# A gated block's sample rows packed into 128 partitions, n times query on DVE, and keys weighed ahead of a split

## The chip, the cores and the metric

The kernel runs on all 8 cores of one Trainium2 chip. The cores do not talk to each other. The time of a run is that of the slowest core, in microseconds (us) on the device. The engines of a core are TensorE (PE in the rows; PEld is its weight load), VectorE (DVE), ScalarE (ACT), GpSimd (POOL) and SyncE (SP), which here issues most of the DMAs.

## What is computed

It is one inference step of an encoder with two layers over fp32 data of width 1024: 1024 prompt tokens, and 8 running streams with 16 new tokens each (the sample). Both share the weights. Layer 0 mixes tokens with an mLSTM, layer 1 with a gated MLP over chunks of 128 tokens, and a SwiGLU follows each. The parts that the change touches, from the reference:

```python
# mLSTM, per head; C and n are the state, w_inter the decay to each token
num = jnp.einsum('bhts,bhsv->bhtv', s, v) + w_inter[..., None] * jnp.einsum('bhvd,bhtd->bhtv', C, q)
den = jnp.sum(s, axis=-1) + w_inter * jnp.einsum('bhd,bhtd->bht', n, q)
h = num / jnp.maximum(jnp.abs(den), jnp.exp(-m_t))[..., None]
...
# gated MLP: 2048 columns of u and of v, four groups of 512
uv = jax.nn.gelu(xn @ w_in)
u, v = jnp.split(uv, 2, axis=-1)
v = layernorm(v, g_v)
mix = jnp.tril(w_s[:, :L, :L])
sv = jnp.einsum('gts,bcsgd->bctgd', mix, vg) + b_s[:, :L].T[None, None, :, :, None]
out = (u * sv.reshape(B, S, MLP_INNER)) @ w_out
```

The normalised rows v of the sample (16 x 2048 per stream) are an output too.

## The kernel before

Each core computes 128 prompt tokens of its own and one stream of 16 sample tokens, so its activations have 144 columns (OWN = 128, TOK = 144), with features on the partitions: `full[:, k, :]` is feature tile k of 8. For the mLSTM state a core also works through the 7 chunks of prior tokens. Weights come in units of 512 KB, eight tiles of 128x128; `dense` (L483) multiplies one unit with `full`, and `project` (L516) does so for the projections back to width 1024. An fp32 matmul shows in the profile as two instructions with one weight load each, so a unit is 16 of them.

Every engine has one stream of instructions in an order written out by hand, with semaphores between the engines. SP issues the unit loads in order into ten slots (`raw`), each as soon as the unit ten places back is used. Stores and smaller loads stand ahead of a given load in the same queue (the `..._AT` constants).

**mLSTM.** The keys of the prior chunks are multiplied on DVE by their weights (`weigh_keys`, L1308) and split into an upper part (ACT, `upper_keys`) and a lower part (DVE, `rest_keys`, L1313). The tiles of prior tokens are split in the same way (`upper` on ACT, L918; `rest` on DVE, L1164; `ahead` does it up to a given number). TensorE then runs seven chunks of 24 matmuls of 512 columns (L693). Ahead of this stands the last output gate, which waits until DVE has copied gate columns out of PSUM (`cols_ok`, L1323 and L1324). After the chunks come two value units, the sums of the weighted keys over tokens (L779, `bank[2]`), the own state of head 0 (`own_state(0)`, L720), and the denominators: the weights `pm` summed over their partitions by a matmul with ones (L788, L792 for the sample), and n times the query `qw` added by four matmuls each (L790 and L795), for which n is spread over 128 columns (`n_own`, `n_smp` L1347). The chain of DVE's `den` (L1416) waits for them.

**Gated block.** For the 16 tiles of v and then the 16 of u TensorE does one unit each; DVE scales by `rinv` (`normal`, L1499), ACT applies GELU (`gelu`, L1117). After every fourth tile of v, `turn_v` transposes 128 prompt tokens (L853) and the 16 sample tokens (L854) of four tiles; DVE copies and takes statistics, ACT copies the sample's rows into `v1s`, which has 16 rows filled and the rest cleared by POOL. During the units of u the norm is finished (root on ACT L1136, `v1` normalised by DVE L1544, `v1s` L1547). From u's unit 8 on (MIX_AFTER) each unit is followed by `mix(j)`: for two tiles one matmul with the prompt's `v1` (128 columns, L878) and one with the sample's `v1s` (16 columns, L879) as weights. DVE adds the bias and multiplies with u (`gated_tiles`, L1524 and L1529), and the output projection (M_BOUT) takes the product.

## Time and profile before

| | us |
|---|---|
| median of 3 runs | 563.62 (563.55 to 564.24) |
| the profiled execution | 564.23 |
| its span, slowest core (core 6) | 562.4 |
| spans of the other cores | 559.9 to 561.6 |
| mean granted TensorE clock, by core | 0.993 to 0.997 |
| DVE busy, share of the span | 33% |
| ACT busy, share of the span | 23% |

The span goes from a core's first instruction to its last; the time of the execution also holds what lies around it. Busy shares are averages over all stages; a matmul's end is modelled, so that starts are the safer reading.

### The profile page before, as it was taken

How to read it: one execution, taken by the hardware profiler on the slowest of the kernel's cores; microseconds unless marked ns; L12 is line 12 of the kernel's file. 1: busy time of each engine (PE TensorE's matmuls, PEld its weight loads, DVE VectorE, ACT ScalarE, POOL GpSimd, SP SyncE). 2: the span in 40 equal slices, each digit the busy share in tenths (PEclk: the TensorE clock that was granted, in tenths of full speed). 3: DMA queues.
4: the chain of work that ended last, by engine and by line, in shares of the span. 5: the costliest groups of instructions: out<-in, count | busy, mean ns of one | idle time of the engine just before them, and what ended most of it. 6: DMA issues, size and time to landing. Idle time of an engine off the chain costs nothing.

```text
span 562.4 us, 10105 instructions; the slowest of 8 cores (559.9 to 562.4 us)
## 1 busy us (share of the span) xinstructions
PE 552.1 (98%) x4329; PEld 539.4 (96%) x4329; DVE 187.4 (33%) x497; ACT 132.1 (23%) x281; POOL 3.6 (1%) x8
## 2 busy tenths in 40 slices
PE   8999999999999999999999999999999999999994
PEld 7999998889999999999999999999999999999994
DVE  3653138655536421212111232444224212111113
ACT  5665426263521200000000132311002000000001
POOL 0000000000000100000000000000000000000000
PEclk8999999999999999999999999999999999999998
DMA  8979579412332799989888788785688888888821
GB/s 224 302 213 318 183 210 288 145 37 75 115 112 75 261 272 299 314 289 263 295 269 277 263 254 258 222 261 185 195 300 265 285 266 273 263 266 274 272 86 42
DMA packets 37092, 127.48 MB, mean 227 GB/s; under 512 B 4372, under 2 KB 6552, under 8 KB 37016
## 3 DMA queue, kind: packets, MB, share of 16 engines
q1 hardware_dynamic: 36464, 125.62, 70.9%
q10 hardware_dynamic: 584, 1.22, 0.9%
q8 instruction: 34, 0.56, 0.4%
q14 instruction: 10, 0.08, 0.1%
HBM read 125.04 MB, written 1.78 MB: 226 GB/s over the span
## 4 chain that ended last, share of the span: by engine, by line
PE 96%; DVE 1%; DMA 1%; ACT 1%; SPq 0%; issue 0%; DVEq 0%; ACTq 0%
PE bank L483 47%; PE bank L516 24%; PE bank L693 7%; PE bank L553 6%; PE bank L493 2%; PE bank L720 2%; PE bank L593 1%; DMA raw<-w_keys 1%; PE bank L582 1%; PE bank L878 1%; PE bank L770 1%; PE bank L594 0%; PE bank L760 0%; PE bank L748 0%; PE bank L560 0%; PE bank L879 0%
## 5 line engine op out<-in xcount | busy, mean ns | idle before, releaser
L483 PE MATMUL bank<-full,raw 128*128 128x144 f32 x2144 | 268.3, 287 | 0.8 <-DVE cols_s L1324 0.8
L483 PEld LDWEIGHTS bank<-full,raw 128*128 128x128 f32 x2144 | 264.3, 190 | 1.4 <-DVE cols_s L1324 1.1
L516 PE MATMUL bank<-hid,raw 128*128 128x144 f32 x704 | 86.6, 286 | 0.0
L516 PEld LDWEIGHTS bank<-hid,raw 128*128 128x128 f32 x704 | 86.4, 190 | 0.0
L1478 DVE TENSOR_TENSOR summed<-bank,rinv 128x144 f32<-128x144 f32 x44 | 13.5, 307 | 131.2 <-PE bank L483 131.1
L1109 ACT ACTIVATE sg<-summed 128x144 f32<-128x144 f32 x44 | 14.2, 323 | 148.8 <-DVE summed L1479 148.8
L1455 DVE TENSOR_TENSOR xT<-xT,bank 128x144 f32<-128x144 f32 x32 | 9.7, 304 | 104.7 <-PE bank L516 104.7
L1097 ACT ACTIVATE sq<-xT 128x144 f32<-128x144 f32 x32 | 10.3, 323 | 125.4 <-DVE xT L1455 125.4
L1164 DVE TENSOR_TENSOR lo<-raw,hi 128x1024 fp32r<-128x1024 f32 x21 | 25.3, 1219 | 26.1 <-ACT hi L918 26.1
L516 PE MATMUL bank<-gated,raw 128*128 128x144 f32 x256 | 31.6, 286 | 0.0
L516 PEld LDWEIGHTS bank<-gated,raw 128*128 128x128 f32 x256 | 31.4, 190 | 0.0
L1499 DVE TENSOR_TENSOR summed<-bank,rinv 128x144 f32<-128x144 f32 x32 | 9.6, 302 | 41.5 <-PE bank L483 41.1
L918 ACT ACTIVATE hi<-raw 128x1024 fp32r<-128x1024 f32 x21 | 21.7, 1048 | 4.1 <-PE bank L693 4.0
L693 PE MATMUL bank<-kw_hi,lo 128*128 128x512 f32 x56 | 22.3, 399 | 0.0
L693 PE MATMUL bank<-kw_lo,hi 128*128 128x512 f32 x56 | 22.1, 394 | 0.0
L693 PE MATMUL bank<-kw_hi,hi 128*128 128x512 f32 x56 | 22.1, 394 | 0.0
L516 PEld LDWEIGHTS bank<-hv,raw 128*128 128x128 f32 x128 | 15.9, 190 | 0.4 <-DVE c_smp L1405 0.4
L516 PE MATMUL bank<-hv,raw 128*128 128x144 f32 x128 | 16.1, 287 | 0.0
L1471 DVE TENSOR_TENSOR hid<-sg,summed 128x144 f32<-128x144 f32 x44 | 13.1, 298 | 0.3 <-ACT sg L1109 0.3
L693 PEld LDWEIGHTS bank<-kw_lo,hi 128*128 128x128 f32 x56 | 10.5, 188 | 2.7
L1479 DVE TENSOR_TENSOR summed<-bank,rinv 128x144 f32<-128x144 f32 x44 | 13.1, 297 | 0.0
L693 PEld LDWEIGHTS bank<-kw_hi,hi 128*128 128x128 f32 x56 | 10.5, 188 | 2.4
(248 smaller groups left out, 512.1 us busy)
## 6 DMA issues: line engine op xcount, KB each, us to landing
raw<-units SPq DMA_DIRECT2D x208, 512.0 KB, 4.8
xp<-prior_x SPq DMA_DIRECT2D x7, 512.0 KB, 6.7
raw<-prior_x SPq DMA_DIRECT2D x7, 512.0 KB, 4.8
raw<-prior_t SPq DMA_DIRECT2D x6, 512.0 KB, 8.8
raw<-w_keys SPq DMA_DIRECT2D x3, 520.0 KB, 8.5
rows<-rows_d ACTq DMA_DIRECT2D x1, 864.0 KB, 9.7
xT<-own SPq DMA_DIRECT2D x4, 144.0 KB, 7.6
raw<-w_keys SPq DMA_DIRECT2D x2, 260.0 KB, 5.5
```

The source lines that it names most:

```text
L483: ins = pe.matmul(out, raw_piece(m)[:, k, :], x[:, k, :], start=(k == 0), stop=(k == KD - 1))
L493: ins = pe.matmul(bank[b][:, 0:TOK], raw_piece(m)[:, k, :], x[:, k, :], start=(k == 0), stop=(k == KD - 1))
L516: ins = pe.matmul(bank[b][:, 0:TOK], raw_piece(m)[:, t % KD, :], x[:, k, :], start=(k == 0), stop=(k == nk - 1))
L553: ins = pe.matmul(bank[key_bank(c, j)][:, 0:HALF], x[:, s, k, :], w[:, k, j, :], start=(k == 0 and n == 0), stop=(k == KD - 1 and n == 2))
L693: ins = pe.matmul(bank[d][:, :], x[:, s, d, :], w[:, r, :, :].rearrange("p j n -> p (j n)"), start=(c == 0 and n == 0), stop=(c == NPRI - ...
L720: ins = pe.matmul(bank[h % 2][:, 0:DV], x[:, k, h * DK:(h + 1) * DK], w[:, at:at + 2, k, :], start=(k == 0 and n == 0), stop=(k == KD - 1 ...
L918: act.activation(hi[:, j % SPLIT, :, :], raw_piece(m), ACT.Copy).then_inc(hi_ok, 1)
L1109: act.activation(sg[:, f % 2, :], summed[:, f % 2, 0, :], ACT.Silu).then_inc(g_silu, 1)
L1164: dve.tensor_tensor(lo[:, slot, :, :], raw_piece(m), hi[:, slot, :, :].bitcast(F32), ALU.subtract)\
L1471: dve.tensor_tensor(hid[:, f, :], sg[:, f % 2, :], summed[:, f % 2, 1, :], ALU.mult).then_inc(hid_ok, 1)
L1478: dve.tensor_tensor(summed[:, f % 2, 0, :], bank[PAIR[f % 3][0]][:, 0:TOK], rinv[:, :], ALU.mult)
L1479: dve.tensor_tensor(summed[:, f % 2, 1, :], bank[PAIR[f % 3][1]][:, 0:TOK], rinv[:, :], ALU.mult)\
```

## The change

- **Packed sample values.** The 16 sample columns of eight tiles of v are copied side by side (`pack`) and transposed in one piece, twice (`turn_rows`): partition 16 i + t then holds token t of tile i, in two halves of 128 columns. Mean and variance are taken over each partition's 256 values and then over the eight partitions of a token by a matmul with `same_tok`. The mixing weights are laid out as a block-diagonal matrix (`mixr`), and two matmuls mix all 16 tiles. The gain comes through two transposes instead of a DMA. The root of ACT moves from tile 2 to tile 5 of u, the normalising from tiles 4 and 5 to tile 6. The rows are stored by eight DMAs.
- **n times query on DVE.** `dn = qw * n + pm` per head, and one matmul with ones for it. The sums for n are taken with one column of ones.
- **Keys.** The weights of chunks 0 to 3 are applied, and the gate columns copied, ahead of the split of the next tile of prior tokens (`ahead(N_WK + NPRI)`).

The diff is cut to its core. Left out are the declarations of tiles and semaphores, the clearing of `v1s` on POOL, and the gain's load. `same_tok` is 1/8 where two partitions have the same token, and 0 elsewhere.

```diff
-                if m == LOAD_GAIN_AT:
-                    sync.dma_start(gv[:, :], v_gain.to_broadcast([DEC_S, INNER])).then_inc(gv_loaded, 16)
-                if m == STORE_ROWS_AT:
+                if STORE_ROWS_AT <= m < STORE_ROWS_AT + 8:
+                    t = m - STORE_ROWS_AT
                     sync.wait_ge(rows_ok, 1)
-                    sync.dma_start(v_rows, gv[:, :]).then_inc(stored, 16)
+                    sync.dma_start(v_rows.rearrange("t (s i f) -> i t s f", s=2, i=8)[t],
+                                   vrow[DEC_S * t:DEC_S * (t + 1), :, :]).then_inc(stored, 16)
...
             for h in range(H):
-                ins = pe.matmul(bank[2][:, h * P:(h + 1) * P], key_sum[:, h * DK:(h + 1) * DK], ones[:, :], start=True,
-                                stop=True)
+                ins = pe.matmul(bank[2][:, h:h + 1], key_sum[:, h * DK:(h + 1) * DK], ones[:, 0:1], start=True, stop=True)
             ins.then_inc(n_mm, 1)
...
-            pe.wait_ge(n_ok, 1)
-            pe.wait_ge(n_smp_ok, 1)
+            pe.wait_ge(dn_ok, H)
             pe.wait_ge(qw_ok, 1)
             pe.wait_ge(p_ok, 2)
-            pe.matmul(bank[3][:, :], ones[:, :], pm[:, :, :].rearrange("p h t -> p (h t)"), start=True, stop=False)
-            for h in range(H):
-                pe.matmul(bank[3][:, h * OWN:(h + 1) * OWN], n_own[:, h, :], qw[:, h, 0:OWN], start=False,
-                          stop=(h == H - 1))
-            pe.matmul(bank[4][:, 0:H * DEC_S], ones[:, :], pm_s[:, :, :].rearrange("p h t -> p (h t)"),
-                      start=True, stop=False)
-            for h in range(H):
-                ins = pe.matmul(bank[4][:, h * DEC_S:(h + 1) * DEC_S], n_smp[:, h, :], qw[:, h, OWN:TOK], start=False,
-                                stop=(h == H - 1))
+            pe.matmul(bank[3][:, :], ones[:, :], dn[:, :, 0:OWN], start=True, stop=True)
+            pe.wait_ge(dn_smp_ok, H)
+            ins = pe.matmul(bank[4][:, 0:H * DEC_S], ones[:, :], dn[:, :, OWN:TOK], start=True, stop=True)
             ins.then_inc(den_mm, 1)
...
-                    pe.wait_ge(bvt_act, g)
                 for i in range(4):
-                    pe.transpose(bank[2][:, i * P:(i + 1) * P], v1T[:, 4 * g + i, 0:OWN], ident)
-                    ins = pe.transpose(bank[3][0:DEC_S, i * P:(i + 1) * P], v1T[:, 4 * g + i, OWN:TOK], ident)
+                    ins = pe.transpose(bank[2][:, i * P:(i + 1) * P], v1T[:, 4 * g + i, 0:OWN], ident)
                 ins.then_inc(bvt_tr, 1)
+            def turn_rows(half):
+                pe.wait_ge(packed, half + 1)
+                if half == 0:
+                    pe.wait_ge(rep_ok, 1)
+                else:
+                    pe.wait_ge(rtr_ok, 1)
+                pe.transpose(bank[3][:, half * P:(half + 1) * P], v1c[:, half, :, :].rearrange("p i t -> p (i t)"), ident)\
+                    .then_inc(rtr_mm, 1)
...
+                if f == 3:
+                    pe.wait_ge(mixw_ok, 1)
+                    pe.wait_ge(block_ok, 1)
+                    pe.matmul(bank[3][:, 0:G_B * DEC_S], same_tok[0:DEC_S, :, :].rearrange("p i t -> p (i t)"),
+                              mixw[0:DEC_S, :, 0:DEC_S], start=True, stop=True).then_inc(rep_mm, 1)
                 if f % 4 == 1 and f > 4:
                     turn_v(f // 4 - 1)
+                if f == 10:
+                    turn_rows(0)
...
                 if j == 0:
-                    pe.wait_ge(ln_ok, 2)
-                    pe.wait_ge(mixw_ok, 1)
-                    pe.wait_ge(rms_ok, 3)
+                    pe.wait_ge(ln_ok, 1)
+                if MIX[j % len(MIX)] == 3 and j < len(MIX):
+                    pe.wait_ge(rmix_ok, 1)
+                if MIX[j % len(MIX)] == 4 and j < len(MIX):
+                    pe.wait_ge(rows_ok, 1)
                 if j >= len(MIX):
...
                 for i in range(2):
-                    f, at = 2 * j + i, i * TOK
-                    g = f // FPG
-                    pe.matmul(b[:, at:at + OWN], v1[:, f * P:(f + 1) * P], mixw[:, g, :], start=True, stop=True)
-                    ins = pe.matmul(b[:, at + OWN:at + TOK], v1s[:, f * P:(f + 1) * P], mixw[:, g, 0:DEC_S],
+                    f = 2 * j + i
+                    ins = pe.matmul(b[:, i * OWN:(i + 1) * OWN], v1[:, f * P:(f + 1) * P], mixw[:, f // FPG, :],
                                     start=True, stop=True)
...
                     turn_v(G_B - 1)
+                    turn_rows(1)
+                if f == 4:
+                    pe.wait_ge(rstat, 1)
+                    pe.matmul(bank[3][:, 256:257], same_tok[:, :, :].rearrange("p i t -> p (i t)"), mean_r[:, 0:1],
+                              start=True, stop=True).then_inc(rmean_mm, 1)
+                if f == 5:
+                    pe.wait_ge(rms_ok, 3)
+                    for half in range(2):
+                        ins = pe.transpose(bank[4][:, half * P:(half + 1) * P],
+                                           gain_r[:, half, :, :].rearrange("p i t -> p (i t)"), ident)
+                    ins.then_inc(gain_mm, 1)
+                    pe.wait_ge(rdev, 1)
+                    pe.matmul(bank[3][:, 257:258], same_tok[:, :, :].rearrange("p i t -> p (i t)"), mean_r[:, 3:4],
+                              start=True, stop=True).then_inc(rvar_mm, 1)
+                if f == 8:
+                    pe.wait_ge(rln_ok, 1)
+                    for half in range(2):
+                        ins = pe.matmul(bank[3][:, half * P:(half + 1) * P], v1r[:, half, :],
+                                        mixr[:, half, :, :].rearrange("p i t -> p (i t)"), start=True, stop=True)
+                    ins.then_inc(rmix_mm, 1)
                 if f >= MIX_AFTER:
...
-                    act.wait_ge(v1s_zero, 1)
-                act.activation(v1s[0:DEC_S, g * GW:(g + 1) * GW], bank[3][0:DEC_S, :], ACT.Copy).then_inc(bvt_act, 1)
+            def turned_rows(half):
+                act.wait_ge(rtr_mm, half + 1)
+                act.activation(v1r[:, half, :], bank[3][:, half * P:(half + 1) * P], ACT.Copy).then_inc(rtr_ok, 1)
...
                 gelu(f, v1T, bv_norm, bv_act)
-                if f % 4 == 1 and f > 4:
-                    turned_v(f // 4 - 1)
+                if f == 10:
+                    turned_rows(0)
...
                 if f == 1:
-                    turned_v(G_B - 1)
-                if f == 2:
+                    turned_rows(1)
+                if f == 5:
                     act.wait_ge(ln_var, 1)
                     act.activation(ln_r[:, 0, 0:1], mv[:, 0, 1:2], ACT.Sqrt, bias=eps_t[:, :])
-                    act.activation(ln_r[0:DEC_S, 1, 0:1], mv[0:DEC_S, 1, 1:2], ACT.Sqrt, bias=eps_t[0:DEC_S, :])\
-                        .then_inc(ln_root, 1)
+                    act.wait_ge(rvar_mm, 1)
+                    act.activation(ln_r[:, 1, 0:1], bank[3][:, 257:258], ACT.Sqrt, bias=eps_t[:, :]).then_inc(ln_root, 1)
...
-            weigh_keys(0)
-            weigh_keys(1)
-            ahead(N_WK + NPRI)
-            for c in range(2, 4):
+            for c in range(4):
                 weigh_keys(c)
...
                 .then_inc(cols_ok, 1)
+            ahead(N_WK + NPRI)
             rest_keys(0)
...
-                if c == 0:
-                    dve.wait_ge(state_loaded, 16)
-                    for h in range(H):
-                        ins = dve.tensor_scalar(n_smp[:, h, :], ones[:, :], c_smp[:, h, DV:VE], None, ALU.mult)
-                    ins.then_inc(n_smp_ok, 1)
                 if c == 2:
...
                     dve.tensor_tensor(pm_s[0:DEC_S, :, :], pm_s[0:DEC_S, :, :], sc_s[:, :, :], ALU.mult).then_inc(p_ok, 1)
+                if c == 5:
+                    dve.wait_ge(state_loaded, 16)
+                    dve.wait_ge(qw_ok, 1)
+                    dve.wait_ge(p_ok, 2)
+                    for h in range(H):
+                        dve.scalar_tensor_tensor(dn[:, h, OWN:TOK], qw[:, h, OWN:TOK], c_smp[:, h, DV:VE], pm_s[:, h, :],
+                                                 ALU.mult, ALU.add).then_inc(dn_smp_ok, 1)
                 if c == 1:
...
             dve.wait_ge(n_mm, 1)
-            dve.tensor_copy(c_own[:, :, DV], bank[2][:, :].rearrange("p (h t) -> p h t", h=H)[:, :, 0])
-            dve.tensor_copy(n_own[:, :, :].rearrange("p h t -> p (h t)"), bank[2][:, :]).then_inc(n_ok, 1)
+            dve.tensor_copy(c_own[:, :, DV], bank[2][:, 0:H]).then_inc(n_ok, 1)
+            dve.wait_ge(n_ok, 1)
+            for h in range(H):
+                dve.scalar_tensor_tensor(dn[:, h, 0:OWN], qw[:, h, 0:OWN], c_own[:, h, DV:VE], pm[:, h, :], ALU.mult,
+                                         ALU.add).then_inc(dn_ok, 1)
             state_part(0)
...
+            dve.tensor_reduce(tok_at[:, :], ident.rearrange("p (i t) -> p t i", i=8), AX.X, ALU.add)
+            link(dve.tensor_reduce(tile_at[:, :], ident.rearrange("p (i t) -> p i t", i=8), AX.X, ALU.add))
+            dve.tensor_scalar(same_tok[:, :, :], over(tok_at[:, :], 8), 1.0 / 8, None, ALU.mult)
+            dve.tensor_copy(gain_r[:, :, :, :].rearrange("p s i t -> p (s i) t"), along(gain[:, G_V:G_V + NF], DEC_S))\
+                .then_inc(block_ok, 1)
             def normal(f, m0, acts, done):
...
                 dve.tensor_copy(v1[:, g * GW:(g + 1) * GW], bank[2][:, :]).then_inc(bvt_dve, 1)
-                dve.wait_ge(bvt_act, g + 1)
-                dve.bn_stats(stat[0:DEC_S, 1, g, :], v1s[0:DEC_S, g * GW:(g + 1) * GW])
                 dve.wait_ge(bvt_dve, g + 1)
-                return dve.bn_stats(stat[:, 0, g, :], v1[:, g * GW:(g + 1) * GW])
+                return dve.bn_stats(stat[:, g, :], v1[:, g * GW:(g + 1) * GW])
+            def pack(half):
+                dve.wait_ge(bv_act, 8 * half + 8)
+                dve.tensor_copy(v1c[:, half, :, :], v1T[:, 8 * half:8 * half + 8, OWN:TOK]).then_inc(packed, 1)
...
                 normal(f, M_BV, bv_act, bv_norm)
+                if f == 4:
+                    dve.wait_ge(rep_mm, 1)
+                    for half in range(2):
+                        for g in range(2):
+                            ins = dve.scalar_tensor_tensor(
+                                mixr[:, half, 4 * g:4 * g + 4, :],
+                                over(bank[3][:, (2 * half + g) * DEC_S:(2 * half + g + 1) * DEC_S], 4), 8.0,
+                                along(tile_at[:, 4 * g:4 * g + 4], DEC_S), ALU.mult, ALU.mult)
+                    ins.then_inc(rep_ok, 1)
+                if f == 9:
+                    pack(0)
                 if f % 4 == 2 and f > 4:
...
                 dve.wait_ge(mix_mm, j + 1)
-                if j >= 1:
-                    dve.wait_ge(gated_ok, j)
                 for i in range(2):
                     f = 2 * j + i
-                    ins = dve.scalar_tensor_tensor(sv[:, i, :], bank[MIX[j % len(MIX)]][:, i * TOK:(i + 1) * TOK],
-                                                   gain[:, G_V + f:G_V + f + 1], mbias[:, f // FPG, :], ALU.mult, ALU.add)
+                    ins = dve.scalar_tensor_tensor(sv[:, f, 0:OWN], bank[MIX[j % len(MIX)]][:, i * OWN:(i + 1) * OWN],
+                                                   gain[:, G_V + f:G_V + f + 1], mbias[:, f // FPG, 0:OWN], ALU.mult,
+                                                   ALU.add)
                 ins.then_inc(mix_ok, 1)
...
                 dve.wait_ge(bu_act, 2 * j + 2)
-                dve.tensor_tensor(gated[:, 2 * j:2 * j + 2, :], sv[:, :, :], u1[:, 2 * j:2 * j + 2, :], ALU.mult)\
+                if j == 0:
+                    dve.wait_ge(rmix_ok, 1)
+                dve.tensor_tensor(gated[:, 2 * j:2 * j + 2, :], sv[:, 2 * j:2 * j + 2, :], u1[:, 2 * j:2 * j + 2, :], ALU.mult)\
                     .then_inc(gated_ok, 1)
...
                 normal(f, M_BU, bu_act, bu_norm)
+                if f == 0:
+                    pack(1)
                 if f == 2:
                     link(turned_v(G_B - 1))
-                    dve.bn_aggr(mv[:, 0, :], stat[:, 0, :, :].rearrange("p g s -> p (g s)"))
-                    dve.bn_aggr(mv[0:DEC_S, 1, :], stat[0:DEC_S, 1, :, :].rearrange("p g s -> p (g s)"))\
-                        .then_inc(ln_var, 1)
+                    dve.bn_aggr(mv[:, 0, :], stat[:, :, :].rearrange("p g s -> p (g s)")).then_inc(ln_var, 1)
+                    dve.wait_ge(rtr_ok, 2)
+                    link(dve.bn_stats(stat_r[:, :], v1r[:, :, :].rearrange("p s f -> p (s f)")))
+                    dve.bn_aggr(mean_r[:, 0:2], stat_r[:, :]).then_inc(rstat, 1)
                 if f == 4:
+                    dve.wait_ge(rstat, 1)
+                    dve.wait_ge(rmean_mm, 1)
+                    dve.tensor_copy(mv[:, 1, 0:1], bank[3][:, 256:257])
+                    link(dve.tensor_tensor(mean_r[:, 2:3], mean_r[:, 0:1], bank[3][:, 256:257], ALU.subtract))
+                    dve.scalar_tensor_tensor(mean_r[:, 3:4], mean_r[:, 2:3], mean_r[:, 2:3], mean_r[:, 1:2], ALU.mult, ALU.add)\
+                        .then_inc(rdev, 1)
+                if f == 6:
                     dve.wait_ge(ln_var, 1)
                     dve.wait_ge(ln_root, 1)
-                    dve.reciprocal(ln_r[:, 0, 1:2], ln_r[:, 0, 0:1])
-                    link(dve.reciprocal(ln_r[0:DEC_S, 1, 1:2], ln_r[0:DEC_S, 1, 0:1]))
+                    link(dve.reciprocal(ln_r[:, :, 1:2], ln_r[:, :, 0:1]))
                     dve.tensor_scalar(v1[:, :], v1[:, :], mv[:, 0, 0:1], ln_r[:, 0, 1:2], ALU.subtract, ALU.mult)\
                         .then_inc(ln_ok, 1)
-                if f == 5:
-                    dve.tensor_scalar(v1s[0:DEC_S, :], v1s[0:DEC_S, :], mv[0:DEC_S, 1, 0:1], ln_r[0:DEC_S, 1, 1:2], ALU.subtract,
-                                      ALU.mult).then_inc(ln_ok, 1)
+                    dve.tensor_scalar(v1r[:, :, :], v1r[:, :, :], mv[:, 1, 0:1], ln_r[:, 1, 1:2], ALU.subtract, ALU.mult)\
+                        .then_inc(rln_ok, 1)
+                if f == 7:
+                    dve.wait_ge(rln_ok, 1)
+                    dve.wait_ge(gain_mm, 1)
+                    dve.tensor_tensor(vrow[:, :, :].rearrange("p s f -> p (s f)"), v1r[:, :, :].rearrange("p s f -> p (s f)"),
+                                      bank[4][:, 0:2 * P], ALU.mult).then_inc(rows_ok, 1)
+                if f == MIX_AFTER:
+                    dve.wait_ge(rmix_mm, 1)
+                    link(dve.tensor_tensor(sv[:, :, OWN:TOK], bank[3][:, 0:2 * P].rearrange("p (f t) -> p f t", f=NF),
+                                           along(gain[:, G_V:G_V + NF], DEC_S), ALU.mult))
+                    for g in range(G_B):
+                        smp = sv[:, FPG * g:FPG * (g + 1), OWN:TOK]
+                        ins = dve.tensor_tensor(smp, smp, over(mbias[:, g, OWN:TOK], FPG), ALU.add)
+                    ins.then_inc(rmix_ok, 1)
                 if f > MIX_AFTER:
...
             add_residual(2, M_BOUT, NF, G_FFN + KD)
-            dve.wait_ge(ln_ok, 2)
-            dve.wait_ge(gv_loaded, 16)
-            dve.tensor_tensor(gv[:, :], gv[:, :], v1s[0:DEC_S, :], ALU.mult).then_inc(rows_ok, 1)
```

## Rows read from the trace of the kernel before

**Rows 1.** Page, busy time: engine, busy us (share of the span), instructions.
```profile
PE 552.1 (98%) x4329; PEld 539.4 (96%) x4329; DVE 187.4 (33%) x497; ACT 132.1 (23%) x281; POOL 3.6 (1%) x8
```

**Rows 2.** Windows: stretch, length, busy us by engine, granted clock, DMA share, GB/s.
```profile
194.00:277.00 83.00, 83.00 (x680) 83.00 (x679) 16.38 (x64) 8.45 (x23) 1.81 (x1) 1.00 0.93 285
```

**Rows 3.** Waits of SP's queue: who waited for whom, us, times, longest.
```profile
SPq L407 <- PE bank L483: 225.4, 126, 11.9
```

**Rows 4.** DMA issues: count, KB each, median us to landing.
```profile
raw<-units SPq DMA_DIRECT2D x208, 512.0 KB, 4.8
```

**Rows 5.** Chain that ended last, gated block: start us, length us, what.
```profile
341.61 7.84 PE bank L483 x64
350.32 7.84 PE bank L483 x64
...
372.76 0.22 PE bank L878 x2
372.98 0.13 PE bank L879 x2
373.11 0.32 PE bank L878 x2
373.43 0.13 PE bank L879 x2
...
393.53 31.46 PE bank L516 x256
```

**Rows 6.** Chain that ended last, n sums and denominators.
```profile
133.09 0.89 PE bank L779 x8
...
136.84 0.86 PE bank L788 x2
137.69 0.89 PE bank L790 x8
138.59 0.17 PE bank L792 x2
138.75 0.85 PE bank L795 x8
```

**Rows 7.** Chain that ended last, small matmuls between units.
```profile
72.78 0.30 PE bank L653 x8
...
75.34 1.96 PE bank L483 x16
77.30 0.31 PE bank L661 x2
77.61 6.09 PE bank L483 x48
```

**Rows 8.** Timeline around the key transposes: start, length, instruction, idle time before.
```profile
83.79 0.16 PE L668 MATMUL bank<-const,wsrow 4*16 4x4 f32 x1
...
84.99 1.23 DVE L1164 TENSOR_TENSOR lo<-raw,hi 128x1024 fp32r<-128x1024 f32 x1 [3.92 <-ACT hi L918]
...
86.71 0.27 PE L676 MATMUL bank<-const,kT 128*16 128x128 f32 x1
...
87.75 2.23 PE L483 MATMUL bank<-full,raw 128*128 128x144 f32 x16 [0.77 <-DVE cols_s L1324]
```

**Rows 9.** Timelines of ACT and DVE, norm of v.
```profile
361.38 0.32 ACT L1117 ACTIVATE u<-summed 128x144 f32<-128x144 f32 x1 [1.72 <-DVE summed L1499]
361.72 1.28 ACT L1136 ACT_TABLE_LOAD   x1
...
365.42 1.35 DVE L1544 TENSOR_SCALAR v<-v,mv,ln_r 128x2048 f32<-128x2048 f32 x1
```

**Rows 10.** Timeline of DVE ahead of the gated block.
```profile
324.70 1.05 DVE L1190 RECIPROCAL rinv<-rms 128x144 f32<-128x144 f32 x1 [2.68 <-ACT rms L952]
```

**Rows 11.** Timeline of DVE in the key loop.
```profile
98.11 0.87 DVE L1347 TENSOR_SCALAR n_smp<-ones,c_smp 128x128 f32<-128x128 f32 x4
...
124.77 1.22 DVE L1164 TENSOR_TENSOR lo<-raw,hi 128x1024 fp32r<-128x1024 f32 x1 [2.15 <-ACT hi L918]
```

More of the change, by code:

```diff
@@ L100 @@
 LOAD_BIAS_AT = M_GU0 + RAW + 34
-LOAD_GAIN_AT = M_BU
 STORE_ROWS_AT = M_GU1 + RAW + 8
@@ L198, in build @@
         gain = const[:, C_GAIN:C_GAIN + N_GAIN]
-        n_own = sq[:, :, :].rearrange("p k t -> p (k t)")[:, QK_W:QK_W + H * P].rearrange("p (h t) -> p h t", h=H)
         key_sum = sq[:, :, :].rearrange("p k t -> p (k t)")[:, 0:QK_W]
@@ L251, in build @@
                 den = pa("den", [P, H, TOK], sub)
+            with ExitStack() as sub:
+                dn = pa("dn", [P, H, TOK], sub)
             pa("hold_sc", [P, H * TOK])
@@ L254, in build @@
             fac = pa("fac", [P, H, TOK])
-            n_smp = pa("n_smp", [P, H, P])
             zp = pa("zp", [P, 2, NPRI, H])
@@ L285, in build @@
             sg = sb("sg", [P, 2, TOK], part)
-            v1s = sb("v1s", [P, INNER], part)
+            v1r = sb("v1r", [P, 2, P], part)
+            vrow = sb("vrow", [P, 2, P], part)
+            v1c = sb("v1c", [P, 2, 8, DEC_S], part)
+            mixr = sb("mixr", [P, 2, 8, DEC_S], part)
+            same_tok = sb("same_tok", [P, 8, DEC_S], part)
+            tok_at = sb("tok_at", [P, DEC_S], part)
+            tile_at = sb("tile_at", [P, 8], part)
+            gain_r = sb("gain_r", [P, 2, 8, DEC_S], part)
             mixw = sb("mixw", [P, G_B, P], part)
             mbias = sb("mbias", [P, G_B, TOK], part)
-            gv = sb("gv", [DEC_S, INNER], part)
-            stat = sb("stat", [P, 2, G_B, 6], part)
+            stat = sb("stat", [P, G_B, 6], part)
+            stat_r = sb("stat_r", [P, 6], part)
+            mean_r = sb("mean_r", [P, 4], part)
             mv = sb("mv", [P, 2, 2], part)
             ln_r = sb("ln_r", [P, 2, 2], part)
-            sv = sb("sv", [P, 2, TOK], part)
+            sv = sb("sv", [P, NF, TOK], part)
             v1 = sb("v1", [P, INNER], part)
@@ L309, in build @@
         used = sem("used")
-        mix_loaded, bias_loaded, gv_loaded, stored = (
-            sem(x) for x in ("mix_loaded", "bias_loaded", "gv_loaded", "stored"))
+        mix_loaded, bias_loaded, stored = (sem(x) for x in ("mix_loaded", "bias_loaded", "stored"))
         consts_ok = sem("consts_ok")
@@ L332, in build @@
             sem(x) for x in ("s_mm", "s_ok", "d_arg", "d_exp", "p_ok", "qw_ok", "kt_tr", "kt_ok"))
-        kx_mm, kx_act, kx_dve, n_sum, n_mm, n_ok, n_smp_ok, den_mm, den_ok = (
-            sem(x) for x in ("kx_mm", "kx_act", "kx_dve", "n_sum", "n_mm", "n_ok", "n_smp_ok", "den_mm", "den_ok"))
+        kx_mm, kx_act, kx_dve, n_sum, n_mm, n_ok, dn_smp_ok, dn_ok, den_mm, den_ok = (
+            sem(x) for x in ("kx_mm", "kx_act", "kx_dve", "n_sum", "n_mm", "n_ok", "dn_smp_ok", "dn_ok", "den_mm", "den_ok"))
         v_ok, c_mm, c_dve, vt_tr, vt_ok = (sem(x) for x in ("v_ok", "c_mm", "c_dve", "vt_tr", "vt_ok"))
@@ L340, in build @@
         gu_norm, g_silu, hid_ok = (sem(x) for x in ("gu_norm", "g_silu", "hid_ok"))
-        bv_norm, bv_act, bvt_tr, bvt_dve, bvt_act = (
-            sem(x) for x in ("bv_norm", "bv_act", "bvt_tr", "bvt_dve", "bvt_act"))
+        bv_norm, bv_act, bvt_tr, bvt_dve = (
+            sem(x) for x in ("bv_norm", "bv_act", "bvt_tr", "bvt_dve"))
         ln_var, ln_root, ln_ok, rows_ok = (sem(x) for x in ("ln_var", "ln_root", "ln_ok", "rows_ok"))
+        block_ok, rep_mm, rep_ok, rtr_mm, rtr_ok, rstat, rmean_mm, rdev, rvar_mm, rln_ok, rmix_mm, rmix_ok, gain_mm, packed = (
+            sem(x) for x in ("block_ok", "rep_mm", "rep_ok", "rtr_mm", "rtr_ok", "rstat", "rmean_mm", "rdev", "rvar_mm",
+                             "rln_ok", "rmix_mm", "rmix_ok", "gain_mm", "packed"))
         bu_norm, bu_act, mix_mm, mix_ok, mixw_ok, gated_ok = (
@@ L347, in build @@
         y_ok = sem("y_ok")
-        smp_zero, v_zero, v1s_zero = (
-            sem(x) for x in ("smp_zero", "v_zero", "v1s_zero"))
+        smp_zero, v_zero = (
+            sem(x) for x in ("smp_zero", "v_zero"))
         rows_d = nc.dram_tensor("rows_d", [H, 3, TOK], F32, kind="Internal").ap()
@@ L453, in _ @@
                 sync.dma_start(y_out[:, k:k + 2, :], full[:, k:k + 2, :]).then_inc(stored, 16)
-            sync.wait_ge(stored, 16 * (4 + KD // 2))
+            sync.wait_ge(stored, 16 * (3 + 8 + KD // 2))
         @block.gpsimd
@@ L466, in _ @@
             nc.gpsimd.memset(v_smp[:, :, :], 0.0).then_inc(v_zero, 1)
-            pool.wait_ge(cn_ok, 2 * H)
-            pool.wait_ge(used, M_GU0 + 1)
-            nc.gpsimd.memset(v1s[:, :], 0.0).then_inc(v1s_zero, 1)
         @block.tensor
```

3 lines of the change are left out of this document (removed).

## The prediction

> **What bounds the kernel now.** I read the page first. TensorE shows work in 98% of the span [rows 1], but busy time alone proves little, since matmuls are pipelined, so the next view is the chain that ended last: nearly all of it is TensorE going from one matmul to the next. The windows then show a granted clock of 1.00 of full speed (the 2.4 GHz level) in the long feed-forward stretch, with the DMA engines 93% busy there [rows 2]. That share could mean that the weights' supply is the bound. The waits of the SP queue say no: it waits for TensorE to free a slot, 126 times and 225 us in one group alone [rows 3]. A load lands 4.8 us after its issue [rows 4], and ten slots of one unit each are ahead of TensorE; a unit (16 passes over 144 columns) lasts 1.96 us [rows 7]. A load may thus take some 19 us before TensorE waits. So the time is the sum of TensorE's passes plus its few gaps, and an edit is worth what it takes out of that sum. DVE and ACT matter only where TensorE waits for them.
>
> **The unit of price.** An fp32 matmul is two passes, each with a weight load; a transpose is one. In the denominators, eight passes of 128 columns take 0.89 us and eight of only 16 columns take 0.85 [rows 6]. Both are 0.11 us a pass: with 128 stationary columns, a narrow matmul costs what its weight load costs. In the column block (16 stationary columns) eight passes take 0.30, or 0.037 each [rows 7].
>
> **1. Transposing v (less TensorE).** From one piece of four units to the next, 350.32 - 341.61 = 8.71 us pass, of which the units are 7.84 [rows 5]: 0.87 for eight transposes, 0.11 each. The four turns lose four transposes each, those of 16 tokens: 16 x 0.11 = 1.74 us off. The two packed ones add 2 x 0.11 = 0.22.
>
> **2. Mixing (less TensorE).** From the first mixing matmul at 372.76 to the output projection at 393.53 are 20.77 us with seven units inside, 13.72 us; 7.05 / 8 = 0.88 us for one mix of eight passes [rows 5]. The pieces 0.22, 0.13, 0.32, 0.13 show that the narrow pair is not cheap, because it makes the wide pair behind it late. Half the passes go: 8 x 0.44 = 3.53 us off. The two packed matmuls against the block-diagonal matrix add four passes, 0.44.
>
> **3. What the packed form adds on TensorE.** The mean and the variance over the eight partitions of a token are one-column matmuls, two passes each, 0.22 + 0.22. Two gain transposes are 0.22. The replicated mixing weights use 16 stationary rows. The nearest case is the matmul with four rows: 0.31 us for itself, and the 48 passes behind it take 6.09 instead of 5.88 [rows 7], together 0.52. The other end is the plain 0.22. The case has the same shape of load (few rows, 128 columns), so I take 0.5. The sum of what is added: 0.22 + 0.44 + 0.44 + 0.22 + 0.5 = 1.82 us, with 1.2 (all narrow passes at 0.037, the 16-row matmul at 0.22: 0.22 + 0.44 + 0.15 + 0.22 + 0.22) and 2.3 (0.1 of exposed load at each of five lone places) as ends.
>
> **4. Denominators.** n times q is now added to the weights on DVE ahead of one matmul with ones, so eight wide and eight narrow passes go: 0.89 + 0.85 = 1.74 us off; the matmuls of 512 and 64 columns stay [rows 6]. What is new is TensorE's wait for DVE. It is covered by the first own-state matmuls, 136.84 - 133.98 = 2.86 us [rows 6]. In that time DVE copies four columns, waits for itself and does four 128x128 operations. Four of that size took 0.87 us [rows 11]; with two operands from memory, 1.3; with copy and handoffs 1.8. About 1 us is left, and were the cover gone this would be a stall of 1.8. The sample's part (four operations over 16 columns) goes into the key loop, where DVE idled 2.15 us for ACT [rows 11], and four larger ones leave that loop.
>
> **5. n sums of one column instead of 128.** Eight passes, 0.89 us now [rows 6]. By the price of a 128-column load they still cost 0.88: I take zero. The other end is 8 x 0.037 = 0.30, that is 0.59 off. The 512-column copy on DVE that goes lay under the own state.
> The Trainium skill (TensorE: Matmul & The Clock Gate, Back-to-back issue gap) gives in its table for the isolated gap about 60 cycles for 1 to 64 columns against 134 for 128. By that alone the n sums would halve, some 0.4 us off, as an estimate from the page; rows 6 speak against it, where 16 columns cost as much as 128.
>
> **6. Keys weighed ahead of the split.** TensorE's last key transpose starts at 86.71, 0.11 us for it, but the next unit starts at 87.75: a gap of 0.93 us [rows 8]. It waits for the two gate columns that DVE copies only after a split that ran 84.99 to 86.22, and two weighings behind it. The trace gives this split's start as held by ACT's upper half. With the four weighings ahead, in time in which DVE idled, the columns are copied at about 84.3, after their transposes (83.79) end, and the gap closes: 0.9 off. Next late could be the first weighed keys' lower half. The split ends at 86.2 as before, the lower half (512 columns, half the split's 1.23) at 86.9, and TensorE needs it at 86.82 + 1.96 = 88.8. The remaining weighings and two key copies lie under the first key chunk.
>
> **7. The new chain of the norm.** It is the only long one. Unit f=5 of u ends; DVE scales (0.3), ACT does GELU (0.32), loads the root's table (1.28), takes two roots of one column (at most 0.3 each); DVE inverts (0.2), normalises v (1.35) and then the packed rows (256 columns, 0.3) [rows 9]: 4.4 us, 4.6 with handoffs. TensorE meanwhile has units 6 to 8 and the four passes in between, 5.88 + 0.44 = 6.3. Cover left: 1.7 us. The earlier handoffs are shorter: the packed mean is ready some 3.0 us after unit 2 (copy, two statistics, two aggregates, at the split's price per column with 0.1 for each start), and two units give 3.9; the deviation some 1.2 us after unit 4, against 1.96. The four set-up operations (two reduces and two copies of at most 256 columns; a split of 1024 columns takes 1.23 [rows 8]) need 1.7 us at most in DVE's idle 2.68 us ahead of the inverse [rows 10]. The five operations that finish the sample's mix, 1.4 us, stand under unit 9. The row product and its wait for the gain leave DVE after the projection, which was covered.
>
> **8. Stores.** The single store of 128 KB becomes eight of 16 KB, each ahead of a load in SP's queue. SP waits for TensorE 225.4 / 126 = 1.8 us each time [rows 3], so the loads behind them are not late. The gain load is gone. POOL's clearing of the sample's v was off the path. I cost this at nothing; a load would have to be held for over ten microseconds to count.
>
> **Sum.** 1.74 + 3.53 + 1.74 + 0.9 - 1.82 = 6.1 us off. The profiled execution took 564.23 us, its span 562.4, so it becomes 558.1, and its span 556.3. It stood 0.6 above the median of 563.62, so the forecast is 563.62 - 6.1 = 557.5 us. Its own range, from the ends of 3, a gap of 0.77 instead of 0.93, and passes at 0.105 to 0.115, is 556.8 to 558.3.
>
> **Rivals.**
> *Narrow passes are really cheap* (0.10). If one column makes a pass of 0.037, the n sums give 0.59 and mean and variance 4 x 0.073 = 0.29 more: 556.6 us. The 16-column row speaks against it; no row has one column with 128 stationary ones.
> *A new wait eats part* (0.16). The likeliest place is TensorE ahead of the packed mix after unit 8, or the variance after unit 5, where ACT and DVE hand over four times. Each would cost what it exceeds its cover by (1.7 and about 0.8 us); with 1 to 2 us lost, 558.5 to 559.6. It is what I trust least, as several prices of tiny operations are estimates from larger rows.
> *Supply is the bound after all* (0.03). With the DMA engines at 93% [rows 2], TensorE's earlier finish would be given back in the next feed-forward stretch: within 0.2% of 563.6. Rows 3 and 4 speak against it.
> *Slower* (0.03). It is one mechanism: the norm's chain through ACT. The root of v now waits in ACT's queue behind the variance matmul, with all later GELUs behind it; if TensorE waits there for DVE, DVE for ACT, and ACT for a table, the stall must pass the cover by more than 6.1 + 1.1 us to be a loss by over 0.2%. That is a chain of 6.3 + 7.2 = 13.5 us where I count 4.6: at 15 us, 557.5 + 15 - 6.3 = 566.2 us.
> The forecast itself: 0.68. Faster by over 0.2% (1.1 us, about what a measurement of this kernel tells from no change) holds 0.94, within it 0.03, slower 0.03. The range takes the forecast, the cheap passes and most of the wait: 556.3 to 559.4.
>
> **What would show it.** TensorE's instructions fall by 16 + 32 + 16 and rise by 2 + 4 + 2 + 2 + 2 + 2, so 50 net of 4329. The mixing stretch should step by 2.40 us a unit instead of 2.85, a turn by 0.44 instead of 0.87. The denominators should be two groups with 1.0 us together, and the n sums again 0.9. There should be no gap at the unit behind the key transposes. Wrong would be: a wait on TensorE for DVE in the gated block or ahead of the denominators; n sums at 0.3; an idle TensorE with a DMA as releaser.

## The result

The changed kernel takes 557.76 us (median of 4 runs, 557.60 to 557.85) against 563.59 before: 5.8 us less, a ratio of 0.9896 with a 95% interval of 0.9880 to 0.9911. The forecast was 557.5. The profiled execution took 557.76 us with a span of 556.0. In every run of two experiments below (the replicating matmul nine times) some cores ran at a lower clock, so their times are not used, and their rows come from the die whose clock stayed up.

The page after the change, busy time by engine, to be read beside [rows 1]:

```profile
PE 546.1 (98%) x4279; PEld 534.1 (96%) x4279; DVE 186.6 (34%) x514; ACT 130.0 (23%) x279; POOL 1.8 (0%) x7
```

TensorE lost 50 instructions and 6.0 us of busy time, and is still busy for 98%. The chain that ended last (start, length, what) shows where, first around the keys, the n sums and the denominators:

```profile
27.01 34.46 PE bank L559 x288
...
86.83 0.11 PE bank L681
...
87.04 1.96 PE bank L489 x16
89.01 39.21 PE bank L699 x168
...
132.13 0.79 PE bank L785 x8
132.92 2.96 PE bank L726 x24
135.88 0.86 PE bank L792 x2
136.73 0.17 PE bank L794 x2
136.90 2.02 PE bank L489 x16
```

In the kernel before, the chain has these two pieces for the last prior keys and the key chunks:

```profile
26.95 34.46 PE bank L553 x288
...
89.98 39.20 PE bank L693 x168
```

The unit behind the key transposes now follows them at once (the last transpose, 0.11 us on L682, stands between 86.83 and 87.04), where [rows 8] had a gap. The key chunks (L699) begin 62.00 us after the last prior keys (L559) begin, which was 63.03: 1.03 off. From the start of the n sums to the next unit of values are 4.77 us, against 6.52 (from 133.09 in [rows 6] to 139.61): 1.75 off. The n sums and the 24 matmuls behind them take 0.79 + 2.96 = 3.75 together, before 3.75 too (136.84 - 133.09).

Then the gated block, in the same view, to be read beside [rows 5]:

```profile
317.27 3.92 PE bank L499 x32
...
325.35 0.36 PE bank L872 x2
325.71 4.12 PE bank L489 x32
329.83 0.44 PE bank L850 x4
...
355.22 0.11 PE bank L860
355.32 5.88 PE bank L489 x48
361.21 0.12 PE bank L904 x2
361.32 2.07 PE bank L489 x16
363.39 0.22 PE bank L909 x2
363.61 0.12 PE bank L913 x2
363.73 5.99 PE bank L489 x48
369.71 0.44 PE bank L918 x4
370.16 0.45 PE bank L892 x4
...
372.57 0.44 PE bank L892 x4
...
387.45 4.66 PE bank L522 x38
```

A turn of v costs 0.44 (L850, four transposes), a mix 0.44 (L892), and the step from one mix to the next is 2.41 us instead of 2.85. The block is 387.45 - 317.27 = 70.18 us long; before it was 73.52 (to 393.53 in [rows 5], from the start of that chain's first two units of v):

```profile
320.01 3.92 PE bank L493 x32
```

That is 3.34 off, and no wait stands between the pieces. What was added can be read piece by piece: a one-column matmul (L904, L913) is 0.12 and makes the unit behind it 0.11 longer (2.07 for 1.96, 5.99 for 5.88), so 0.23; the replicating matmul (L872) is 0.36 with 0.20 behind it.

The three differences sum to 1.03 + 1.75 + 3.34 = 6.12 us. The spans differ by 6.4. Of the rest, 0.10 is in the output projection behind the block (31.36 us for 31.46), and most of what is left at the end of the span, where SP waits 1.9 us for the last store to land instead of 2.2. How much time DVE has to spare shows in its timeline of the changed kernel (start, length, instruction, idle time before it):

```profile
133.16 1.14 DVE L1444 SCALAR_TENSOR_TENSOR dn<-qw,c_own,pm 128x128 f32<-128x128 f32 x4
...
361.71 0.22 DVE L1603 SCALAR_TENSOR_TENSOR mean_r<-mean_r 128x1 f32<-128x1 f32 x1
...
367.51 0.41 DVE L1611 TENSOR_SCALAR v1r<-v1r,mv,ln_r 128x256 f32<-128x256 f32 x1
```

The n times query is in place at 134.3, 1.6 us ahead of the matmul with ones at 135.88. The deviations are ready at 361.9, 1.7 us ahead of their matmul at 363.61. The packed rows are normalised at 367.9, 1.8 us ahead of the packed mix at 369.71.

### The profile page after: what moved, and what is told of

Its sections match the earlier page's. It is cut to its first block, busy times and chain, and to the rows that moved or that the text cites. A ratio compares the mean times of both kernels' runs of the same rounds, so it can differ in the third digit from the quotient of the medians.

```text
span 556.0 us, 10018 instructions; the slowest of 8 cores (553.7 to 556.0 us)
## 1 busy us (share of the span) xinstructions
PE 546.1 (98%) x4279; PEld 534.1 (96%) x4279; DVE 186.6 (34%) x514; ACT 130.0 (23%) x279; POOL 1.8 (0%) x7
## 4 chain that ended last, share of the span: by engine, by line
PE 97%; DMA 1%; DVE 1%; ACT 1%; issue 0%; DVEq 0%; SPq 0%; ACTq 0%
PE bank L489 47%; PE bank L522 24%; PE bank L699 7%; PE bank L559 6%; PE bank L499 2%; PE bank L726 2%; PE bank L599 1%; PE bank L588 1%; DMA raw<-w_keys 1%; PE bank L776 1%; PE bank L892 1%; PE bank L600 0%; PE bank L766 0%; PE bank L754 0%; PE bank L566 0%; PE bank L757 0%
## 5 line engine op out<-in xcount | busy, mean ns | idle before, releaser
L1513 DVE TENSOR_TENSOR summed<-bank,rinv 128x144 f32<-128x144 f32 x44 | 13.5, 308 | 131.2 <-PE bank L489 131.1
L699 PE MATMUL bank<-kw_hi,lo 128*128 128x512 f32 x56 | 22.3, 399 | 0.0
L699 PE MATMUL bank<-kw_lo,hi 128*128 128x512 f32 x56 | 22.1, 394 | 0.0
L699 PE MATMUL bank<-kw_hi,hi 128*128 128x512 f32 x56 | 22.1, 394 | 0.0
L699 PEld LDWEIGHTS bank<-kw_lo,hi 128*128 128x128 f32 x56 | 10.5, 188 | 2.7
L699 PEld LDWEIGHTS bank<-kw_hi,hi 128*128 128x128 f32 x56 | 10.5, 188 | 2.5
```

Source lines behind the costliest of these rows:

```text
L699: ins = pe.matmul(bank[d][:, :], x[:, s, d, :], w[:, r, :, :].rearrange("p j n -> p (j n)"), start=(c == 0 and n == 0), stop=(c == NPRI - ...
L1513: dve.tensor_tensor(summed[:, f % 2, 0, :], bank[PAIR[f % 3][0]][:, 0:TOK], rinv[:, :], ALU.mult)
```

## The experiments

Stretches of the chain are compared below, since they repeat to 0.01 us from run to run, while the whole times of one kernel spread over up to 3.2 us (562.70 to 565.87 for the first kernel below).

**Each part alone.** The kernel before with the order on DVE only:

```diff
-            weigh_keys(0)
-            weigh_keys(1)
-            ahead(N_WK + NPRI)
-            for c in range(2, 4):
+            for c in range(4):
                 weigh_keys(c)
...
+            ahead(N_WK + NPRI)
             rest_keys(0)
```

> The kernel before with only the order of weighing and splitting changed on DVE. Theory (TensorE's sum): the gap ahead of the unit behind the key transposes closes and nothing later gives it back, so 1.0 us less than before (563.6 to 562.6) and no idle time there in the timeline. Rival (it is given back at the key chunks, which then wait for the first lower half): no change, and an idle piece ahead of the first key chunk.

Measured: ratio to before 0.9986 (0.9973 to 0.9999), about 0.8 us off. Its chain around the transposes:

```profile
86.69 0.11 PE bank L676
86.80 1.96 PE bank L483 x16
88.76 6.31 PE bank L693 x27
```

The key chunks begin at once. They begin 61.99 us after the last prior keys (26.77 in this chain), 1.04 less than before. Nothing is given back: counted in the same way the n sums start 1.02 us earlier (105.12 for 106.14).

The kernel before with n times query on DVE, and the n sums of one column, only. Of the edit the matmul for the prompt's denominators:

```diff
-            pe.matmul(bank[3][:, :], ones[:, :], pm[:, :, :].rearrange("p h t -> p (h t)"), start=True, stop=False)
-            for h in range(H):
-                pe.matmul(bank[3][:, h * OWN:(h + 1) * OWN], n_own[:, h, :], qw[:, h, 0:OWN], start=False,
-                          stop=(h == H - 1))
+            pe.matmul(bank[3][:, :], ones[:, :], dn[:, :, 0:OWN], start=True, stop=True)
...
```

> The kernel before with only n times query moved to DVE and the n sums at one column. Theory: 1.75 us less (561.85), all of it between the first own state and the next value unit; the n sums still take 0.8 to 0.9 us in the chain. Rival (cheap one-column passes): 2.35 us less, n sums at 0.3. Rival (TensorE waits for DVE's four operations): under 1 us less, with an idle piece ahead of the denominators.

Measured: 0.9973 (0.9962 to 0.9984), 1.5 us off. In its chain the stretch is 139.64 - 134.87 = 4.77 us, as in the changed kernel, so 1.75 off:

```profile
134.87 0.78 PE bank L779 x8
135.66 2.96 PE bank L720 x24
138.61 0.86 PE bank L786 x2
...
139.64 2.02 PE bank L483 x16
```

The kernel before with the packing only (all of the diff between the units of v and the row stores):

> The kernel before with only the sample's values packed. Theory: 3.35 us less (560.25), the stretch from the first unit of v to the output projection at 70.2 instead of 73.5 us. The three parts alone then add up to 6.1 us, the whole change measured 5.8. Rival (the gaps hide one another): the sum of the three is off from the whole by over 0.6 us.

Measured: 0.9935 (0.9916 to 0.9955), 3.7 us off. Its block is 70.19 us long (320.47 to 390.66 in its chain). The three ratios together make 1.1% off, and the whole change 1.0%: the parts add up, within the intervals.

**Does one column make a pass cheap?** First the changed kernel with wide sums again (DVE then copies the one column of each head that is wanted, which the cut below leaves out):

```diff
-                ins = pe.matmul(bank[2][:, h:h + 1], key_sum[:, h * DK:(h + 1) * DK], ones[:, 0:1], start=True, stop=True)
+                ins = pe.matmul(bank[2][:, h * P:(h + 1) * P], key_sum[:, h * DK:(h + 1) * DK], ones[:, :], start=True, stop=True)
...
```

> The changed kernel with the n sums at 128 columns again (only the column of each head that is wanted is copied out). Theory (a pass with 128 stationary columns costs its weight load, 0.11 us): no change from the changed kernel, 557.8. Rival (one-column passes are cheap): 0.6 us slower, 558.4.

Measured: 0.9889 (0.9874 to 0.9904), as the changed kernel. The chain shows the sums and the matmuls behind them in another split but with the same sum, 0.89 + 2.85 = 3.74 us:

```profile
133.09 0.89 PE bank L785 x8
133.98 2.85 PE bank L726 x24
136.83 0.86 PE bank L792 x2
```

So narrowing the n sums was worth nothing to TensorE. Then the one-column sums five times over:

```diff
-            for h in range(H):
+            for h in [h for h in range(H) for _ in range(5)]:
                 ins = pe.matmul(bank[2][:, h:h + 1], ...
```

> The changed kernel with every one-column n sum done five times: 32 more passes of one column over 128 stationary columns, same result. Theory (a pass costs its weight load, 0.11 us): the group's stretch grows from 0.8 to 4.3 us, 3.5 us more. Rival (the load is hidden or skipped where the same weights stand, or one column is cheap, 0.037 us): 1.2 us more.

Measured, in one run of 565.30 us: on core 5, the slowest, 4.76 us for the 40 passes, 3.97 more than for 8, and another 2.4 us in the 24 matmuls behind them, which took 5.33 instead of 2.96. Neither theory had the second part. The windows show the clock that went with it (stretch, length, busy us by engine, granted clock, DMA share, GB/s):

```profile
129.09:133.01 3.92, 3.92 (x35) 3.92 (x34) 2.91 (x7) 1.96 (x4) 0.00 (x0) 1.00 0.22 28
133.01:137.77 4.76, 4.76 (x40) 4.76 (x40) 0.00 (x0) 0.29 (x1) 0.00 (x0) 0.90 0.58 197
137.77:143.10 5.33, 5.33 (x25) 5.33 (x26) 1.30 (x5) 0.00 (x0) 0.00 (x0) 0.50 0.02 3
```

The granted clock was full before the narrow passes, 0.90 within them and 0.50, the 1.2 GHz level, behind them. TensorE shows as busy all the time, but each pass moved a single column. On cores 0, 4 and 7 the granted clock was 1.00 until the passes ended. The chain of core 0:

```profile
130.35 4.36 PE bank L785 x40
134.71 4.48 PE bank L726 x24
```

There the 40 passes took 4.36 us, 0.11 each and 3.57 more than for 8, where the theory had 3.5. The rival of 0.037 is out. The matmuls behind them ran at a granted clock of 0.62. The clock fell on all eight cores, within the row or behind it: the two pieces together took 8.80 to 10.49 us, against 3.75 in the changed kernel, whose granted clock was 1.00 in both. These passes are the only change, so a long row of narrow passes costs more than its own time.

**The matmul over 16 rows.** The replicating matmul nine times, once over 16 and once over all 128 rows (the second is shown):

```diff
-                    pe.matmul(bank[3][:, 0:G_B * DEC_S], same_tok[0:DEC_S, :, :].rearrange("p i t -> p (i t)"),
-                              mixw[0:DEC_S, :, 0:DEC_S], start=True, stop=True).then_inc(rep_mm, 1)
+                    for _ in range(9):
+                        ins = pe.matmul(bank[3][:, 0:G_B * DEC_S], same_tok[:, :, :].rearrange("p i t -> p (i t)"),
+                                        mixw[:, :, 0:DEC_S], start=True, stop=True)
+                    ins.then_inc(rep_mm, 1)
```

> The changed kernel with the matmul of 16 stationary rows that replicates the mixing weights done nine times. Theory (few rows cost an exposed load each time): one took 0.36 us and 0.20 more behind it, so eight more add about 8 x 0.5 = 4 us or, if the exposed part is paid once per switch between few and all rows, 8 x 0.22 = 1.8 us. These are the two readings it tells apart.

> As the kernel with nine, but over all 128 rows (the rows behind 16 of the masked weights are zero, so the result is the same). Theory: nine take 18 x 0.11 = 1.98 us with nothing exposed, so the unit behind them is again 1.96; against the run with 16 rows it is less by 0.34 us or more. Rival (rows don't matter, it is the wait that exposes the load): the same time as with 16 rows.

Measured, in the chains of core 6 of each (16 rows, then 128 rows):

```profile
324.68 2.15 PE bank L873 x18
326.83 4.12 PE bank L489 x32
```

```profile
323.98 1.95 PE bank L873 x18
325.93 3.98 PE bank L489 x32
```

Nine over 16 rows take 2.15 us; one took 0.36, so each further one costs 0.22, two plain weight loads. The surplus is paid per switch: 0.14 ahead of the first and 0.2 in the two units behind. Over 128 rows these two units take 3.98, hardly more than two clean ones (3.92). The second reading holds, and 0.3 us of the 0.56 is the price of the few rows alone. That this price is a weight load that nothing covers is argued from its size; no row shows it apart. With 16 rows the two units behind took 5.79 us on cores 4 and 5, with a granted clock of 0.70 and 0.71 over them, after these 2.15 us of narrow work; on cores 6 and 7 it stayed at 1.00. With 128 rows they took 3.98 on all four cores of that die.

**How much cover has the norm's chain?** One, two or three more operations over v on DVE ahead of the normalising:

```diff
                     link(dve.reciprocal(ln_r[:, :, 1:2], ln_r[:, :, 0:1]))
+                    for _ in range(3):
+                        link(dve.tensor_scalar(gated[:, :, :].rearrange("p f t -> p (f t)")[:, 0:INNER], v1[:, :], 1.0, None,
+                                               ALU.mult))
```

> One more operation over v (1.25 us) on DVE ahead of the normalising. Theory (cover of 1.8 us): no wait on TensorE ahead of the packed mix; from the end of the variance matmul to the unit after the first mix 8.84 us, as without it. Rival (the cover read from the trace is not real): a stall of up to 1.25 us.

> Two more operations (2.5 us). Theory: 0.7 us of wait on TensorE ahead of the packed mix, and since three cost 2.0 us of wait and as much again by a lower clock behind it, the question is whether a short wait costs more than itself: 9.5 us for the stretch if the clock holds, about 11.4 if it falls as with three.

> The changed kernel with three more operations over v, some 1.3 us each, on DVE ahead of the normalising (written where nothing is read). The cover ahead of the packed mix was read as 1.8 us. Theory: 3.9 - 1.8 = 2.1 us of stall on TensorE ahead of the packed mix after unit 8, and the time grows by that. Rival (no such cover matters, since the next queue absorbs it): no stall. Other rival (DVE's later scaling makes TensorE wait as well): over 3 us more.

From the three units ahead of the packed mix to the end of the unit behind the first mix the changed kernel takes 8.84 us. With one operation more it is again 8.84; with two it is 9.89; with three 12.81. The waits, from TensorE's timelines with two and with three, and the windows behind the wait with three, all on the slowest core:

```profile
370.96 0.71 PE L918 MATMUL bank<-mixr,v1r 128*128 128x128 f32 x4 [0.78 <-DVE v1r L1614]
```

```profile
370.83 0.98 PE L918 MATMUL bank<-mixr,v1r 128*128 128x128 f32 x4 [2.04 <-DVE v1r L1614]
```

```profile
370.83:371.81 0.98, 0.98 (x5) 0.98 (x6) 0.71 (x3) 0.56 (x2) 0.00 (x0) 0.65 0.64 230
371.81:375.61 3.80, 3.80 (x23) 3.80 (x22) 1.06 (x5) 0.09 (x1) 0.00 (x0) 0.64 0.20 73
```

The cover is real and is about 1.8 us: 1.25 us of delay is free, 2.5 makes TensorE wait 0.78, 3.75 makes it wait 2.04. The short wait cost 1.05 us, its own length and 0.27 in the packed mix behind it (0.71 for 0.44), on all eight cores.

The long wait stood on all eight cores too, but did not cost the same on each. On six of them the stretch took 11.14 or 11.15 us, 2.3 more than without a wait, with a granted clock of 1.00 behind it: there the theory's stall of 2.1 us is also about what it cost. On core 7, which the rows show, it took 12.81 and on core 4 12.82, 3.97 more and nearly twice the wait, because the granted clock was 0.65 and 0.64 in the 4.8 us behind it (0.58 over 4.1 us on core 4), and a unit took 2.94 us instead of 1.96 (3.56 on core 4). Why the clock fell on these two alone is open. The rival with over 3 us named another reason, and the whole time of this run, 561.03 us, can't decide for it: core 1, whose clock held, has the same span as core 7, 559.2 us, as it had begun its prior keys later.

**A version that goes on.** Over the changed kernel it replicates over all 128 rows, takes mean and variance in one matmul, and loads the gain of the rows by DMA:

```diff
-                    pe.matmul(bank[3][:, 256:257], same_tok[:, :, :].rearrange("p i t -> p (i t)"), mean_r[:, 0:1],
+                    pe.matmul(bank[3][:, 256:258], same_tok[:, :, :].rearrange("p i t -> p (i t)"), mean_r[:, 0:2],
                               start=True, stop=True).then_inc(rmean_mm, 1)
...
-                        ins = pe.transpose(bank[4][:, half * P:(half + 1) * P],
-                                           gain_r[:, half, :, :].rearrange("p i t -> p (i t)"), ident)
...
+                    sync.dma_start(vrow[DEC_S * t:DEC_S * (t + 1), :, :],
+                                   v_gain.rearrange("o (s i f) -> i o s f", s=2, i=8)[t].to_broadcast([DEC_S, 2, P]))\
+                        .then_inc(gain_mm, 16)
```

> The changed kernel with three more passes saved on TensorE: the replicating matmul over all 128 rows, mean and variance in one matmul of two columns (mean of the squares less the square of the mean), and the gain of the rows by DMA instead of two transposes. Theory (TensorE's sum): 0.56 - 0.25 = 0.3, 0.23 and 0.22 us, together 0.75 less than the changed kernel, with the shorter chain doing nothing by itself. Rival (the eight small gain loads hold up the weights, or the chain gets longer): no gain, or TensorE waits for a DMA.

> The changed kernel itself on the same chip and with the same runs of the kernel before, for comparison with the next version: 1.0 to 1.1% less than before.

Measured: 0.9872 (0.9850 to 0.9894) for this version, 0.9883 (0.9863 to 0.9903) for the changed kernel beside it. The times alone can't tell them apart. The chain of the new version can:

```profile
317.51 3.92 PE bank L505 x32
...
325.60 0.17 PE bank L878 x2
325.76 3.98 PE bank L495 x32
...
361.12 0.12 PE bank L910 x2
361.23 7.95 PE bank L495 x64
...
386.92 1.10 PE bank L528 x9
```

The block is 69.41 us long, 0.78 less than the 70.19 of the changed kernel beside it (0.75 expected): 0.17 and 3.98 for the replication, one one-column matmul gone, and the two transposes. No load was late. The profiled spans hide this gain (556.0 us here, 556.1 for the changed kernel beside it), mostly because SP waited 2.5 us for the last store to land, against 1.9.

## Why the prediction was right

- **What bounds the kernel.** TensorE's sum: all three parts alone moved the time by what they took out of it, and the supply rival is out, since no piece behind the block grew (the next feed-forward stretch takes 82.32 and 43.13 us in both kernels).
- **Turns and mixes (1, 2).** 0.44 for each was forecast and is what the chain shows.
- **Added passes (3).** 1.82 was forecast; 0.22 + 0.44 + 0.46 + 0.22 + 0.56 = 1.90 came. The few-rows term was 0.5 for 0.56, chosen from a matmul over four rows, and the experiment with 128 rows showed that the surplus is the switch.
- **Denominators (4).** 1.74 forecast, 1.75 measured; DVE had 1.6 us left where I counted 1.
- **n sums (5).** Zero forecast, zero measured, and further passes of one column cost 0.11 us each while the clock holds. By the table for the isolated gap in the Trainium skill (TensorE: Matmul & The Clock Gate, Back-to-back issue gap) some 0.4 us would have gone, an estimate in proportion to its cycles (their difference, 74 cycles a pass at 2.4 GHz, would make 0.25 for eight passes); the runs show none of it, and the measurement decides.
- **Keys (6).** 0.9 forecast, 1.03 measured: the gap of 0.93 and 0.10 in the unit behind it (from its start to the first key chunk 1.97 us after the wait, 1.87 without one), which I left out.
- **The norm's chain (7).** 4.6 us forecast from the end of unit 5, about 4.5 measured (363.4 to 367.9), and the cover of 1.7 was 1.8. The earlier handoffs had more cover than I gave them (1.7 for the variance where I had 0.8).
- **The sum.** 6.1 forecast, 6.12 in the chain. That the two agree to 0.02 is partly luck: the keys gave 0.13 more than forecast, while turns and mixes gave 0.06 less and the added passes cost 0.08 more. The medians differ by 5.8, the spans by 6.4, so a forecast to 0.3 us is as good as this measurement.
- **What was wrong.** The price of a stall in the rivals. I let a wait cost what it exceeds its cover by. A wait of 2.04 us cost 2.3 us on six cores but 3.97 on two, by the clock behind it, and the slowest core sets the time. The rival "slower" could thus have come with a far shorter chain than 13.5 us: by the ratio of these two cores a stall of some 3.7 us, a chain of about 10, as an estimate from that one run.

## What to carry to other kernels

When TensorE is the sum, count passes, not columns, up to 128 of these: with 128 stationary columns an fp32 pass over 1, 16 or 128 columns costs the same 0.11 us, so packing eight narrow operands into one full one pays, and narrowing the moving side alone does not. Use all 128 rows where the rest is zero anyway, since a switch to 16 rows and back cost 0.3 us. And before making a chain of small operations longer, measure its cover: a wait beyond it costs a little more than its own length, and about twice that where the clock falls behind it.

## What the runs showed of the hardware that I had not expected

- A row of 40 one-column passes, TensorE busy without a gap, brought the granted clock down on all eight cores; on the slowest it was 0.50 in the 5.33 us behind. On two of four cores it also fell behind 2.15 us of 16-row passes.
- A wait of 0.78 us left the clock at 1.00. One of 2.04 us was followed by 0.65 and 0.64 on the slowest core and by 0.58 on another, and by 1.00 on the other six.
- When a core gets to its last prior keys varies most. They began at 26.95 us in the kernel before, and between 26.09 and 28.71 in the other profiles whose chain shows their start. This spread of 2.6 us is larger than two of the three parts of the change, and whole times scatter with it. In four profiles in which TensorE's work behind the prior keys takes the same time (the changed kernel twice, the wide sums, one late operation) these keys end at 61.47, 61.62, 62.42 and 62.90 us, and the executions took 557.76, 557.93, 558.75 and 559.23: the difference is 496.29 to 496.33 in all four. What makes a core late there is open.
